# A two-layer hybrid decoder step on eight cores: first unit, page loads, first attention, residual joints and second attention rearranged

**Profile.** How to read it: one execution, slowest core, us unless ns; L and a number is a source line. 1 busy time by engine, 2 the same in 40 slices (tenths; PEclk the granted TensorE clock), 3 DMA queues, 4 the chain that set the end, 5 groups by cost and what they waited for, 6 DMA issues and landing times.

```text
span 801.5 us, 12528 instructions; the slowest of 8 cores (777.4 to 801.5 us)
## 1 busy us (share of the span) xinstructions
PE 738.1 (92%) x5401; PEld 687.4 (86%) x5401; DVE 479.1 (60%) x643; ACT 324.2 (40%) x418; POOL 72.5 (9%) x92
## 2 busy tenths in 40 slices
PE   0696999989998999999999998999999899999996
PEld 0696989645897999999999998999997578899996
DVE  1853233569568667456465465655565633499995
ACT  2531001356253444244243342433442333577773
POOL 2353010250000000000000001010000000000000
PEclk9997999989999999999999999999999879999999
DMA  8545153441043556456657944764675724599970
GB/s 216 205 152 164 53 191 116 150 134 31 2 158 120 174 202 214 157 193 210 212 181 239 274 158 139 238 244 166 239 258 181 227 102 158 162 331 340 345 267 27
DMA packets 23303, 146.91 MB, mean 183 GB/s; under 512 B 3103, under 2 KB 3151, under 8 KB 9616
## 3 DMA queue, kind: packets, MB, share of 16 engines
q1 hardware_dynamic: 15984, 111.98, 41.9%
q0 software_dynamic: 7264, 34.13, 13.5%
HBM read 142.94 MB, written 14.07 MB: 196 GB/s over the span
## 4 chain that ended last, share of the span: by engine, by line
PE 80%; DVE 10%; DMA 5%; ACT 2%; issue 2%; SPq 0%; DVEq 0%; ACTq 0%
PE pp L634 67%; DMA raw<-in_wts 3%; DVE wlo L1010 3%; DMA xr<-in_xb 2%; DVE h_lo L1100 2%; PE pp L903 2%; PE pp L888 2%; PE pp L827 1%; PE pp L804 1%; PE pp L711 1%; DVE v L1359 1%; PE pp L897 1%; ACT whi L1499 1%; PE pp L801 1%; PE pp L814 1%
## 5 line engine op out<-in xcount | busy, mean ns | idle before, releaser
L1010 DVE TENSOR_TENSOR wlo<-raw,whi 128x2048 fp32r<-128x2048 f32 x104 | 237.9, 2289 | 92.2 <-ACT whi L1499 91.0
L1499 ACT ACTIVATE whi<-raw 128x2048 fp32r<-128x2048 f32 x104 | 198.0, 1914 | 212.1 <-DMA raw<-in_wts 206.4
L634 PE MATMUL pp<-whi,h_hi 128*128 128x256 f32 (+1 forms) x528 | 153.2, 290 | 27.1 <-DVE h_lo L1100 26.4
L634 PE MATMUL pp<-wlo,h_hi 128*128 128x256 f32 (+1 forms) x528 | 150.2, 285 | 6.1 <-issue 6.1
L634 PE MATMUL pp<-whi,h_lo 128*128 128x256 f32 (+1 forms) x528 | 149.8, 284 | 0.7 <-issue 0.4
L634 PE MATMUL pp<-h_hi,whi 128*128 128x332 f32 (+2 forms) x448 | 140.1, 313 | 5.8 <-DVE h_lo L1100 5.6
L634 PE MATMUL pp<-h_lo,whi 128*128 128x332 f32 (+2 forms) x448 | 137.5, 307 | 0.0
L634 PE MATMUL pp<-h_hi,wlo 128*128 128x332 f32 (+2 forms) x448 | 137.4, 307 | 0.0
L634 PEld LDWEIGHTS pp<-whi,h_hi 128*128 128x128 f32 (+1 forms) x528 | 100.5, 190 | 30.2 <-issue 24.7
L634 PEld LDWEIGHTS pp<-wlo,h_hi 128*128 128x128 f32 (+1 forms) x528 | 100.7, 191 | 6.5 <-issue 6.5
L634 PEld LDWEIGHTS pp<-whi,h_lo 128*128 128x128 f32 (+1 forms) x528 | 100.9, 191 | 0.0
(11 more groups left out here) (259 smaller groups left out, 1153.8 us busy)
## 6 DMA issues: line engine op xcount, KB each, us to landing
raw<-in_wts SPq DMA_DIRECT2D x104, 1024.0 KB, 6.4
out_o_d<-in_d POOLq DMA_DIRECT2D x15, 544.0 KB, 6.4
vpage<-in_cache_v POOLq DMA_DIRECT2D x1, 3328.0 KB, 24.0
poolm<-in_poolm POOLq DMA_DIRECT2D x4, 664.0 KB, 7.0
kpage<-in_cache_k POOLq DMA_DIRECT2D x1, 2048.0 KB, 16.9
out_o_d<-in_d POOLq DMA_DIRECT2D x4, 504.0 KB, 5.2
x<-in_xa SPq DMA_DIRECT2D x2, 664.0 KB, 14.0
kpage<-in_cache_k POOLq DMA_DIRECT2D x1, 1280.0 KB, 11.8
```

Of the source, the lines that this page charges most:

```text
L634: last = pe.matmul(out, l, r, start=(k == 0 and m == 0), stop=(k == KT - 1 and m == 2))
L1010: dve.tensor_tensor(wlo_v[slot_of(n)], kw(raw[slot_of(n)]), whi_v[n % NW].bitcast(F32), ALU.subtract).then_inc(wlo_ready, 1)
L1499: act.activation(whi[n % NW][:, :], raw[slot_of(n)][:, :], ACT.Copy).then_inc(whi_ready, 1)
```

**Timings so far.**

| | before |
|---|---|
| time, median of 3 runs | 805.4 us (802.79 to 809.13) |
| profiled execution | 803.33 us, span of the slowest core 801.5 us |
| PE busy | 738.1 us (92%) |
| DVE busy | 479.1 us (60%) |
| ACT busy | 324.2 us (40%) |
| POOL busy | 72.5 us (9%) |
| DMA moved | 146.91 MB, mean 183 GB/s |
| chain that ended last | PE 80%, DVE 10%, DMA 5%, ACT 2%, issue 2% |

**Reference program.**

```
def rmsnorm(x, g):
    y = x * rsqrt(mean(x * x, axis=-1) + 1e-6)
    return y * g
# layer 0: pooling mixer | differential attention
h = rmsnorm(x, g_mix);  proj = h @ w_in                 # u, q, k, v
logits = q . k / 8, masked;  p = softmax(logits)        # two maps m = 0, 1 per head
a = p[:, :, 0] - lam * p[:, :, 1]
o = rmsnorm(a @ v, subln_g) * (1 - lam_init)            # norm over the 128 features of a head
x = x + concat([pool_mix(u), o]) @ w_out                # the samples also see 2048 cached positions
x = x + square(relu(rmsnorm(x, g_mlp) @ w_up)) @ w_down
# layer 1: gated short convolution | dilated window attention, then the same residual and MLP
...
return rmsnorm(x, g_out), and the new caches
```

**Modification.** The first unit of the input projection runs over eight PSUM banks in two passes (columns 0 to 3 of all five token tiles, then 4 to 7), is copied out unscaled and scaled in place later; the squares of the input go to ScalarE in two large instructions and are added in a tree. The pages of cached keys are gathered one by one, each after a job of the dense part. In the first attention the mask is added by VectorE in the instruction that finds the maximum, the scores are negated, the division by the sum is moved to the output, the product comes out with queries on partitions, and the head norm uses sums along the row with transposes behind it. At both residual joints of layer 0 the last low halves stand ahead of the additions of squares and of the split of the weights. In the second attention the first maximum stands ahead of the cached scores, and an exponent is taken ahead of the loop. Cut to its core:

```diff
-        SQUARES = [0, KT, 2 * KT]
-        TOTAL = [4, 0, 0]
+        SQUARES = [0, 4, 4 + KT]
+        TOTAL = [0, 0, 0]
+
+        def first_bank(J):
+
+            return bank[J if J < 4 else 7]
...
-            def low_half_squares():
-
-                pool.wait_ge(s_x[0], 32)
-                for src, c0, w in half(0):
-                    last = pool.tensor_tensor(sq[0][:, 0:4, c0:c0 + w], src[:, 0:4, 0:w], src[:, 0:4, 0:w], ALU.mult)
-                last.then_inc(n_low_half, 1)
-                pool.wait_ge(n_low_half, 1)
-                pool.tensor_tensor(sq[0][:, 0:2, :], sq[0][:, 0:2, :], sq[0][:, 2:4, :], ALU.add).then_inc(n_low_half, 1)
-                pool.wait_ge(n_low_half, 2)
-                pool.tensor_tensor(sq[0][:, 0, :], sq[0][:, 0, :], sq[0][:, 1, :], ALU.add).then_inc(n_low_half, 1)
...
-            pages_of(0, "k", 0, 8, flat(kpage), s_k[0][0])
-            pages_of(0, "k", 8, 16, flat(kpage0), s_k[0][1])
+            for p in range(16):
+                pool.wait_ge(job_done, JOB0[U_V] - 1 + p)
+                if p in (6, 11):
+                    g = p // 5 + 1
+                    pool.wait_ge(pm_ps, g - 1)
+                    load(poolm[g % 2], a["poolm"][:, 4 * N1 * g:4 * N1 * (g + 1)].rearrange("p (i n) -> p i n", i=4),
+                         s_pm[g % 2])
+                keys = kpage[:, p:p + 1] if p < 8 else kpage0[:, p - 8:p - 7]
+                pages_of(0, "k", p, p + 1, flat(keys), s_k[0][p // 8])
...
+            def first_unit():
+
+                pe.wait_ge(wlo_ready, 1)
+                for ks in (range(4), range(4, KT)):
+                    for J in range(JOB0[U_U + 1]):
+                        n, form, what, c0, w, i = JOBS[J]
+                        for k in ks:
+                            pe.wait_ge(h_ready, 2 * (k + 1))
+                            for m, (wt, act_) in enumerate(((whi_v[0], h_hi), (whi_v[0], h_lo), (wlo_v[0], h_hi))):
+                                last = pe.matmul(first_bank(J)[0:w, 0:256], act_[:, k, c0:c0 + w], wt[:, k, :],
+                                                 start=(k == 0 and m == 0), stop=(k == KT - 1 and m == 2))
+                        if ks[0]:
+                            last.then_inc(job_done, 1)
...
-                    if i == 2:
-                        pe.wait_ge(s_m0[1], 16)
-                    for m in range(2):
-                        pe.matmul(pp[2 + i % 2][0:w, 512 * m:512 * m + 512], ident_r[0:w, 0:w], mask0r[j][0:w, :],
-                                  start=True, stop=False)
                     for m in range(2):
                         last = pe.matmul(pp[2 + i % 2][0:w, 512 * m:512 * m + 512], q0[64 * m:64 * m + 64, h, c0:c0 + w],
-                                         k0[64 * m:64 * m + 64, h, TS:N0], start=False, stop=True)
+                                         k0[64 * m:64 * m + 64, h, TS:N0], start=True, stop=True)
...
-                        last = pe.matmul(bank[2 + i % 2][:, 0:w], v0[:, kb, P * h:P * h + P],
-                                         pt_p[i % 2][:, P * kb:P * kb + w], start=(kb == 0), stop=(kb == 3))
+                        last = pe.matmul(bank[2 + i % 2][0:w, 0:P], pt_p[i % 2][:, P * kb:P * kb + w],
+                                         v0[:, kb, P * h:P * h + P], start=(kb == 0), stop=(kb == 3))
...
-            def head_sums(i):
-
-                pe.wait_ge(hn["sq"], 2 * i + 2)
-                if i:
-                    pe.wait_ge(hn["v"], 1)
-                for h in range(2):
-                    last = pe.matmul(bank[4 + h][:, 0:N1 - TS], ones, hsq[:, 2 * i + h, TS:N1], start=True, stop=True)
-                last.then_inc(hn["sum"], 1)
+            def head_turn(h):
+
+                pe.wait_ge(hn["x"], h + 1)
+                for j, (c0, w) in enumerate(QT0):
+                    last = pe.transpose(bank[4 + h][:, c0:c0 + w], o_t[0:w, 3 * h + j, :], ident[0:w, 0:w])
+                last.then_inc(hn["t"], 1)
...
+                    if s == 1:
+                        pe.wait_ge(sa["ev"], 1)
...
-            SUM_AT = (5, 1, 1)
+            SUM_AT = (8, 2, 1)
             NORM_START = {JOB0[n]: f for f, n in enumerate(NORM_U)}
-            dense(U_U, U_V + 1)
+            first_unit()
+            dense(U_U + 1, U_V + 1)
...
-            head_sums(0)
+            pe.wait_ge(wlo_ready, U_O + 2)
             sample_output(0)
-            head_sums(1)
+            head_turn(0)
+            pooled_half(2)
+            head_turn(1)
+            head_turn(2)
             sample_head_sums()
-            pooled_halves()
+            pooled_half(3)
+            head_turn(3)
+            pooled_half(0)
+            pooled_half(1)
...
+                    ends = {U_M - 1: 1, U_K1 - 1: 2}.get(n)
                     for J in range(JOB0[n], JOB0[n + 1]):
                         evacuate(J)
                         if J - 1 in UP1_AT:
                             hidden_low(J - 1)
+                        if ends:
+                            for k in (4, 5) if J == JOB0[n] else (6, 7):
+                                low(ends, k)
                     if U_O1 < n < U_M1:
                         turned_low(n - U_O1 - 1)
                     if n == U_M1 - 1:
                         turned_low(3)
+                    if ends:
+                        for k in range(1 if ends == 1 else 4, KT):
+                            add_square(ends, k)
                     for later in AHEAD[n]:
                         split_lo(later)
                     for f, last in ((1, U_M), (2, U_K1)):
-                        if last - 3 <= n < last:
-                            for k in range(2 * (n % 4) - 2, 2 * (n % 4) + 2 * (n == last - 1)):
+                        if last - 3 <= n < last - 1:
+                            for k in range(2 * (n % 4) - 2, 2 * (n % 4)):
                                 low(f, k)
-                                add_square(f, k) if k else None
+                                if f == 2 and k:
...
-            def high_half_squares():
-                for k in range(5, KT):
-                    add_square(0, k)
-                dve.wait_ge(n_low_half, 3)
-                dve.tensor_tensor(sq[0][:, 4, :], sq[0][:, 4, :], sq[0][:, 0, :], ALU.add).then_inc(n_total, 1)
+            def input_squares(step):
+
+                if step == 2:
+                    dve.wait_ge(n_sq, 4)
+                n = 2 ** step
+                ins = dve.tensor_tensor(sq[0][:, 0:n, :], sq[0][:, 0:n, :], sq[0][:, n:2 * n, :], ALU.add)
+                if step:
+                    link(ins)
+                else:
+                    ins.then_inc(n_total, 1)
+
+            def unscaled(J):
+
+                n, form, what, c0, w, i = JOBS[J]
+                dve.wait_ge(job_done, J + 1)
+                dve.tensor_copy(u0[0:w, i, 0:256], first_bank(J)[0:w, 0:256]).then_inc(job_free, 1)
...
-                    sv = pp[2 + u][0:w, :].rearrange("p (m n) -> p m n", m=2)
-                    dve.tensor_reduce(st[0:w, 2 * u:2 * u + 2], sv, AX.X, ALU.max, negate=True).then_inc(p0["m"], 1)
+                    if i in (0, 2):
+                        dve.wait_ge(s_m0[i // 2], 16)
+                    for m in range(2):
+                        s_ = pp[2 + u][0:w, 512 * m:512 * m + 512]
+                        dve.tensor_tensor_reduce(out=s_, in0=s_, in1=masks0[j][0:w, :], scale=-1.0, scalar=-3 * NEG,
+                                                 op0=ALU.add, op1=ALU.min,
+                                                 accum_out=st[0:w, 2 * u + m:2 * u + m + 1]).then_inc(p0["m"], 1)
...
-                    dve.tensor_scalar(e0, e0, rs[:, 0:1], None, ALU.mult)
-                    link(dve.tensor_tensor(rs[:, 1:2], rs[:, 1:2], neglam[0:w], ALU.mult))
+                    link(dve.tensor_scalar(rs[:, 1:2], rs[:, 1:2], st[0:w, 8 + 2 * u:9 + 2 * u], neglam[0:w], ALU.mult,
+                                           ALU.mult))
...
-                    dve.tensor_copy(o_f[:, h, c0 + skip:c0 + w], bank[2 + i % 2][:, skip:w]).then_inc(p0["o"], 1)
+                    dve.tensor_scalar(o_t[0:w, i, :], bank[2 + i % 2][0:w, 0:P], st[0:w, 16 + 2 * (i % 2):17 + 2 * (i % 2)],
+                                      None, ALU.mult).then_inc(p0["o"], 1)
...
-                    v = v4[:, h, TS:N1]
-                    dve.wait_ge(hn["root"], h // 2 + 1)
-                    link(dve.reciprocal(v, v))
-                    if h == 0:
-                        dve.wait_ge(hn["s_sum"], 1)
-                        dve.tensor_scalar(v_s[:, :], bank[6][:, 0:4 * TS], 1.0 / P, EPS, ALU.mult,
-                                          ALU.add).then_inc(hn["s_v"], 1)
-                    dve.scalar_tensor_tensor(out=v, in0=o_f[:, h, TS:N1], scalar=hg[:, 0:1], in1=v, op0=ALU.mult,
-                                             op1=ALU.mult).then_inc(hn["x"], 1)
-                    if h == 0:
-                        dve.wait_ge(hn["s_root"], 1)
-                        link(dve.reciprocal(r_s, r_s))
```

(134 more changed lines are left out.)

59 lines of the change are left out of this document (26 added, 33 removed).

**Estimate beforehand.** TensorE, busy for 92% of the span, was taken to set the end by what it computes or waits for in the touched stretches. Terms 5 + 6 + 4 + 5 + 6 + 2 = 28 us, taken as 27, gave 778 us, range 762 to 795.

**After the run.** The kernel now needs 5.6% less time.

| | before | after |
|---|---|---|
| executions compared | 802.79 to 809.13 us | 760.66 and 760.94 us |
| ratio | | 0.9442 (95% interval 0.9353 to 0.953) |
| profiled execution | 803.33 us, span 801.5 us | 760.66 us, span 758.9 us |
| spans of cores 0 to 3 | 790.7 to 801.5 us | 753.2 to 758.4 us |
| spans of cores 4 to 7 | 777.4 to 788.1 us | 750.5 to 758.9 us |

The kernel became 44.6 us faster (805.4 to about 760.8 us, the latter from two executions). The median of all five executions after is 784.59 us, because in three of them one die ran at a lower clock; the comparisons use the two others.

What follows compares the result with a forecast made beforehand.

Steps and rivals of the forecast that it cites:

- Start: First unit of the input projection: columns 0 to 3 first leave about 48 fewer matmuls after the last low half, 5 us.
- Key pages one by one: Sixteen key page gathers: one page per job gives back most of 7.3 us of TensorE's issue waits, 6 us.
- First attention: Head tiles: mask leaves TensorE, about 0.45 us per tile on the path; of 5.4 us, 4 counted.
- Tail of the first attention: Behind the first attention: four reciprocals of 2.10 us and sums over heads become work on columns of twelve values, 5 us.
- Residual joints: At each joint, a weight split of 2.20 us and additions of squares now stand behind the low halves, 3 us twice.
- Second attention: Maximum ahead of cached scores and exponent table loaded early, against a piece of 1.28 us: 2 us.
- The way to the other side: ScalarE and masked reduces bound every head tile, 1 us more; freed time becomes waiting for weights; 812 us; slower: chance 0.02.

**Why the direction came out right, the sum too small, and most of its parts mis-sized.**

What was measured: 805.4 to 760.8 us, 44.6 us or 5.6% faster. The forecast was 778 us (762 to 795), from a sum of 28 us. The median of all five executions (784.59 us) lies in that range, the two that are compared (760.66 and 760.94 us) just under it; against those the sum missed 17 us. The main cause of the outcome is that waits and work were moved out of TensorE's way at six places, five of which gained, and that at three of them (the page gathers, the residual joints, the second attention) TensorE's granted clock had fallen to its lower level (0.5, 1.2 GHz instead of 2.4) behind the wait, so that the wait cost more than itself. Put back alone, these three brought the half clock back and cost 12, 10 and 11 us. The forecast had counted only the waits.

- **Start, forecast 5 us by splitting the first unit in two passes.** The start gained 7 us (3 up to the first matmul, 4 behind it) on cores 4 to 7, which nothing else held up there, but one pass instead of two gave back only 1.6. The step that failed is the one that put all of it on TensorE's order. The 3 us up to the first matmul are GpSimd: with its two multiplies back alone it took 4.46 us from the first high half to the first matmul, as before, instead of 1.64, and VectorE's low half took 2.20 us instead of 0.56 while GpSimd multiplied. Some 2 us of the 7 were not tried alone; GpSimd's additions, beside which two more low halves of before took 2.70 and 1.44 us instead of 0.56 and 0.41, are a candidate. The Trainium skill, "GPSIMD Engine Reference", Specifications, says that GpSimd shares its SBUF interfaces with VectorE and contends with VectorE instructions that have two SBUF inputs; this low half has two, and the trace agrees.
- **Key pages one by one, forecast 6 us.** The mechanism was right and the size half. The 7.3 us of issue are the visible part; behind them TensorE ran at half clock for 10 us or more. With the pages in bursts again two cores of one die lost 13 us between 55 and 75 us, and the lowest time rose from 760.66 to 772.74 us. In the profiled execution of before all four cores of one die lost 11 to 13 us there and the other four nothing. Why TensorE's instructions come late during the gathers, and why on one die only, is open.
- **First attention, forecast 4 us by moving the mask.** It gained 4.6 to 5.2 us in the median. The mask on TensorE again costs 2 to 3.4 of them, so the rest comes with the scaling of 495 ns a tile that is gone and the other edits of the loop, which were not tried alone. On four cores a short stretch of half clock took part of it back.
- **Tail of the first attention, forecast 5 us.** It gained nothing: 27.3 us before, 27.7 after. The forecast counted reciprocals (four of 2.10 us) and sums that go away, and took as gain what TensorE had not filled with the output projection. What it left out is that with them gone the chain of square, root and scaling leaves TensorE idle (3.0 us in one wait), since all of its work on the output projection now stands behind that wait, and that its clock then falls to half for 3.4 to 6.8 us on every core: twelve matmuls took 3.41 us instead of 1.96. With two of the pooled parts moved ahead the tail took 23.1 us, this half clock was gone from all eight cores, and the kernel took 756.1 us. The root needs a table load of 1.28 us in that chain; the Trainium skill, "ScalarE: Activation LUTs", section "What ACT_TABLE_LOAD costs", has 1283 ns for it, and the trace agrees.
- **Residual joints, forecast 3 us twice.** The stretch through both gained 9.5 to 9.8 us. The split of 2.20 us and the additions did stand in the chain; what was left out is the half clock of 3.4 to 6.8 us at the first joint and 3.4 us at the second, on every core. With the order of before alone the kernel took 771.07 us.
- **Second attention, forecast 2 us.** It gained 8 to 10 us, the largest miss. The cached scores kept TensorE waiting for 1.9 us and the exponent's table for 1.1 us, and then all eight cores ran at half clock for 10 to 20 us. With the cached scores first again the kernel took 771.73 us and the half clock came back on all eight cores, for 7 to 20 us. The Trainium skill, "TensorE: Matmul & The Clock Gate", section "What's actually happening", says that a hardware monitor sets the clock by how busy the array has been recently, with two levels; the rows agree in the two levels, 0.50 and 1.00 in the windows with nothing else over a whole stretch, and in the fall behind idle time. Why it then stayed at 0.50 in windows in which TensorE was busy for 10.00 of 10 us, no run here settles.
- **The way to the other side**, ScalarE and the masked reduces as the bound of every tile at 1 us more, came true in one half. VectorE did become the bound of a step of the first attention, but the step takes 2.7 us against 3.05 before, so the loop got shorter; ScalarE did not bind (on core 2 it was busy for 20.7 us of 28 in the loop, VectorE for 26.3 and TensorE for 25.7).

So the sum was nearer than its parts deserved, and by luck: on cores 4 to 7, which had no stop at the pages, the gain was 29 us against the 28 forecast, made of 7 (start), 0 (pages), 4.6 (first attention), 0 (tail), 9.5 (joints) and 8 us (second attention) where 5, 6, 4, 5, 6 and 2 had been expected. With the stop the slowest core gained 43 us. Undone one by one, the page order, the second attention, the joints and the GpSimd squares cost 12, 11, 10 and 3 us (the last not clear of the noise of whole executions), 36 to 37 of the 44.6.

**What to carry to other kernels.**

Read the granted clock window by window before you price a wait of TensorE: here waits of some 3 us cost 9 us at the second attention and about 5 us at each residual joint, and their removal gave that back. When a serial chain gets shorter but TensorE's filler work (work that could fill the wait) stands behind it, put the filler in front first. Look at the duration of the same instruction at different times; one that took four times as long here had a neighbour, GpSimd. The gather of sixteen pages cost 12 us less spread over the jobs than issued at once. And compare stages from a common event: the arrival of the input moved the first matmul by up to 5 us from core to core, in the same kernel.

**What the runs showed of the hardware.**

- VectorE's `scalar_tensor_tensor` with two SBUF inputs (128 x 332) took 2.20 us, and in the kernel before up to 2.70 us, while GpSimd ran a `tensor_tensor`, and 0.55 us alone. It ended 0.2 to 0.4 us behind GpSimd's instruction, as if it had waited for nearly all of it.
- With sixteen indirect gathers issued together, TensorE waited for its own instructions, 1 to 2 us for each one to three matmuls, for about 10 us, on cores of one die only.
- Behind a window with 2.4 us of idle time at the second attention the clock stayed at 0.5 for 7 to 20 us (eight cores) although TensorE was busy (10.00 of 10 us) in those windows. At the first joint, with 3.3 us of idle time, it stayed there for 3.4 to 6.8 us.
- The masked reduce, which also writes its 512 columns, took 711 ns, against 1214 ns for a plain reduce of 1024: with 141 ns of reading the result, twice, it is 40% more work for VectorE than the plain one.
